# X and y kept tile by tile, front weights cast early, and the long input's second transform stage begun ahead of its gated branch

## The chip, the cores and the metric

The kernel runs on all 8 cores of one Trainium2 chip, four cores on each die. Every core runs the same program on its own data, without talking to the others. The metric is the device time of the slowest core in microseconds (us). The engines of a core are PE (TensorE, matmul), DVE (VectorE), ACT (ScalarE), POOL (GpSimd) and SP (SyncE, which here only issues DMAs); each runs its own instruction list in order and waits on semaphores for the others.

## The reference, cut to what matters

Two inputs go through the same two-layer trunk: `x_prompt` (8 sequences of 2048 tokens, one per core, called slab "p") and `x_sample` (one sequence of 16384 tokens, 2048 per core with a halo, called slab "s"). D_MODEL is 1024.

```python
def mixer_ab(h, w_in, sgu_gain, w_s, b_s, w_out):
    p = h @ w_in
    u = gelu(p[..., :D_A]); v = gelu(p[..., D_A:2 * D_A]); f = p[..., 2 * D_A:]
    v = rmsnorm(v per head, sgu_gain)                     # chunks of 128 tokens
    s = einsum('hpq,bnqhd->bnphd', w_s, vc) + b_s
    a = u * s                                             # the gated branch
    ff = fftn(f, axes=(sequence, within group), norm='ortho').real
    return concat([a, ff]) @ w_out

def trunk(x, ...):                                        # DEPTH = 2
    layer 0: x = x + mixer_ab(rmsnorm(x)); x = x + conv_ffn(rmsnorm(x))
    layer 1: x = x + mixer_c(rmsnorm(x));  x = x + conv_ffn(rmsnorm(x))
    return rmsnorm(x, final_norm)
```

The Fourier transform of the long input runs over all 16384 tokens, so it is made in two stages: stage A transforms along one axis for 128 blocks and stores the result Z in DRAM, stage B and stage P transform along the other and project.

## The kernel before, in words

**Slabs and stages.** Slab "p" is computed whole, then slab "s". Each goes: a front (norm 4, gated branch, transform), the output projection `oab`, a conv FFN (layer 0), mixer C, a conv FFN (layer 1), the final norm (norm 3) and the store of y. The residual stream lives in `XR` (f32, 8 chunks of 128 channels by 2054 columns), cut into the five column tiles of `TT` (412, 411, 411, 411, 409 columns). Norms, linears and stores go tile by tile. In DRAM, x and y lie as [128 partitions, 8 chunks, 2048 (or 2054) columns], so one partition's part of a tile is 8 rows of about 1644 bytes, 8192 bytes apart.

**The order.** It is written out by hand as a list of steps (`front_p`, `front_s`, `after_front`, with the 128 blocks of stage A spread through slab "p"), and every engine walks the same list and issues its own share. `vv`/`uu` are the v and u projections of the gated branch (L1394, L1404), `sp` the spatial product (L1418), `gt` the gate (L1091, L1098), `sq`/`ns`/`rs`/`h` the four steps of an RMS norm (ACT square L756; PE sum L1337; ACT Ln and Exp L768, L770; DVE and POOL products L1011, L1234, L1238). `wp` folds the channel transform into the f weights (L1489, weights `wfT`), `zb` is stage B for one of 64 pairs (L1509, evicted by ACT at L871 and DVE at L1149 in turn), `zh` its halo (L1520), `zp` stage P for four pairs (L1544, evicted at L978 to L982). In slab "s", `front_s` mixes two lists by shares of their planned costs: a, the gated branch (6 tiles of 384 columns), and b, the second stage (64 `zb`, 16 `zp`); a starts a tenth ahead.

**The norm before the front.** Norm 4 has a gain per channel. DVE makes six of the eight chunks of slab "p" with one three-operand instruction (all eight in slab "s"); POOL makes the last two with two instructions each (gain L1234, then root L1238).

**Weights.** All weights come as f32 units of 128 x 1024 by SP (`weights_to`, L613) into `WSTR` (3 buffers), and ACT casts them to bf16 (`cast_to`, L714) into `WBFR` (6 buffers); the v and u weights of the front go to `SCR` instead. A load waits for the cast three units before it. In slab "s" `WBFR` holds the Z pairs (3 buffers of 2) during stage B and `WSTR` the input of stage P.

**SP's queue.** SP issues in program order and stops at each wait: x tile 0 of "p", 12 small constants, x tile 1, weights and x tiles in turn, the table TAB, then weights to the end of "p"; then 4 `wfT` units, the stores of y tiles 0 to 3 of "p" (L633, each after its norm), 8 v and u units for "s", x of "s" (L626, tiles of 384 columns), y tile 4, and the Z pairs (L680) with the later x tiles between.

Of the kernel before, what the change touches and what calls it, by code (L numbers as in the profile page):

```python
# [6 lines left out]
F32 = mybir.dt.float32  # L7
# [6 lines left out]
D = 1024  # L14
# [13 lines left out]
HC = 6  # L28
EPS = 1e-6
# [33 lines left out]
def build_program():  # L63
# [17 lines left out]
    CD_d = din("CD", [128, 3, 128], BF16)
    WA_d = din("WA", [128, 128], BF16)
# [4 lines left out]
    yout = {s: nc.dram_tensor("y_" + s, [128, 8, 2048], F32, kind="ExternalOutput").ap() for s in SLABS}  # L87
# [32 lines left out]
    mask3 = {s: maskt[s][:, 0:48].rearrange("p (c m) -> p c m", c=8) for s in SLABS}  # L120
# [39 lines left out]
    EDG = WSTR[:, 2048:3048].rearrange("p (c n) -> p c n", c=8)  # L160
# [402 lines left out]
    def x_ready(s, n, t):  # L563

        if n == 4:
            return S_xin[t][s]
# [11 lines left out]
    def norm_parts(s, n, t):  # L578

        if (s, n) != ("s", 4):  # L580
            return [(X, *TT[t], 0)]
# [18 lines left out]
    def sp_program(e):  # L600
# [64 lines left out]
        for t in range(4):  # L665
            store("p", t)
# [1068 lines left out]
```

## Time and profile before

| | us |
|---|---|
| median of 3 runs | 3251.68 (3249.41 to 3493.63) |
| the profiled execution | 3250.78 |
| its span, core 3, the slowest | 3249.2 |
| spans of the 8 cores | 3216.8 to 3249.2 |
| busy: PE, DVE, ACT, POOL | 2891.7 (89%), 2132.9, 1881.3, 1199.9 |
| all DMA | 387.51 MB, mean 119 GB/s |

Times below count from the start of core 3's span. A group of rows ending in [x <-E ...] gives how long the engine had been idle before and what it then waited for. "SPq" rows are DMA issues; their length is that of a run of issues with the waits between them, not of the transfers.

### The profile page before, as it was taken

The numbers are of one execution on the slowest core, as the hardware profiler recorded it, in microseconds if no ns is written. First come the engines' busy times: TensorE is split into PE (matmuls) and PEld (weight loads), VectorE is DVE, ScalarE is ACT, GpSimd is POOL, SyncE is SP. The second block draws the span as 40 slices with busy tenths as digits, with TensorE's granted clock in tenths as the row PEclk, the third lists the DMA queues.
The fourth block names the chain that finished last, engine by engine and source line by source line (L and its number), as shares of the span: only waits on it lengthen the run. The fifth ranks groups of instructions, "written<-read, shape, count | busy, mean of one in ns | idle before, by whom it ended". The sixth has DMA issues, their size and how long they took to land.

```text
span 3249.2 us, 59292 instructions; the slowest of 8 cores (3216.8 to 3249.2 us)
## 1 busy us (share of the span) xinstructions
PE 2891.7 (89%) x17700; PEld 1608.6 (50%) x17700; DVE 2132.9 (66%) x3503; ACT 1881.3 (58%) x2697; POOL 1199.9 (37%) x1088
## 2 busy tenths in 40 slices
PE   2789999999989899999818879999999999999994
PEld 1345555554444455555406655555554555555552
DVE  2647768667544776766815437867778557877875
ACT  3446868766565686776624326745645436745742
POOL 2404566665453466666401104312213004312313
PEclk8899999999999999999959989999999999999997
DMA  8022364552455235445496552222221232222117
GB/s 212 27 68 95 129 188 142 172 171 96 136 177 181 89 125 184 145 162 184 81 211 193 167 168 95 81 77 79 71 87 53 69 101 87 72 88 81 67 58 104
DMA packets 140929, 387.51 MB, mean 119 GB/s; under 512 B 13776, under 2 KB 35536, under 8 KB 140496
## 3 DMA queue, kind: packets, MB, share of 16 engines
q1 hardware_dynamic: 103760, 283.03, 29.3%
q10 hardware_dynamic: 36864, 100.68, 9.4%
q8 instruction: 158, 2.59, 0.3%
q14 instruction: 147, 1.20, 0.1%
HBM read 333.33 MB, written 50.33 MB: 118 GB/s over the span
## 4 chain that ended last, share of the span: by engine, by line
PE 66%; DVE 10%; issue 7%; ACT 7%; DMA 6%; POOL 2%; ACTq 1%; SPq 1%; DVEq 0%; POOLq 0%
PE PS L1359 27%; PE PS L1326 24%; PE PS L1375 6%; DVE HR L1011 2%; DMA WSTR<-wpack 2%; PE PS L1544 2%; DVE SCR L1024 2%; DMA Z_s<-SCR 2%; ACT SCR L912 1%; PE PS L1337 1%; DVE SCR L1031 1%; ACT WBFR L714 1%; DMA WBFR<-Z_s 1%; PE PS L1498 1%; PE PS L1394 1%
## 5 line engine op out<-in xcount | busy, mean ns | idle before, releaser
L1359 PE MATMUL PS<-HR,WBFR 128*128 128x413 bf16 (+1 forms) x7040 | 1255.6, 340 | 22.2 <-DVE SCR L1027 19.7
L1359 PEld LDWEIGHTS PS<-HR,WBFR 128*128 128x128 bf16 x7040 | 687.6, 98 | 582.1 <-issue 38.0
L1326 PE MATMUL PS<-BR,WBFR 128*128 128x411 bf16 (+2 forms) x4800 | 866.5, 339 | 47.5 <-ACT WBFR L714 14.5
L1251 POOL TENSOR_TENSOR BR<-SCR 128x411 bf16<-128x411 f32 (+1 forms) x440 | 433.3, 989 | 917.2 <-ACT SCR L743 650.4
L990 DVE TENSOR_TENSOR XR<-PS,XR 128x411 f32<-128x411 f32 (+2 forms) x800 | 459.1, 583 | 364.6 <-PE PS L1326 361.0
L1326 PEld LDWEIGHTS PS<-BR,WBFR 128*128 128x128 bf16 x4800 | 464.2, 98 | 439.9 <-issue 78.2
L714 ACT CAST WBFR<-WSTR 128x1024 bf16<-128x1024 f32 (+1 forms) x408 | 389.6, 988 | 302.2 <-PE PS L1326 260.6
L1271 POOL TENSOR_SCALAR SCR<-SCR,stat 128x1024 bf16<-128x1024 f32 x128 | 365.8, 2858 | 21.9 <-POOL stat L1269 21.9
L1024 DVE SCALAR_TENSOR_TENSOR SCR<-PS,fcw_s,SCR 128x411 f32<-128x411 f32 (+1 forms) x440 | 281.3, 639 | 124.4 <-ACT SCR L781 124.1
L781 ACT ACTIVATE SCR<-PS,fcb_s,fcw_s 128x411 f32<-128x411 f32 (+1 forms) x440 | 303.3, 689 | 96.2 <-PE PS L1359 94.7
L1375 PE MATMUL PS<-HR,WBFR 128*128 128x413 bf16 (+3 forms) x1920 | 349.7, 343 | 9.5 <-DVE XR L990 4.6
L788 ACT ACTIVATE SCR<-PS,fcb_s,fcw_s 128x411 f32<-128x411 f32 (+1 forms) x440 | 301.7, 686 | 48.1 <-PE PS L1359 47.2
L1035 DVE SCALAR_TENSOR_TENSOR SCR<-PS,fcw_s,SCR 128x411 f32<-128x411 f32 (+1 forms) x440 | 284.3, 646 | 50.5 <-DVE SCR L1031 6.0
L1027 DVE SCALAR_TENSOR_TENSOR SCR<-PS,fcw_s,SCR 128x411 f32<-128x411 f32 (+1 forms) x440 | 284.2, 646 | 45.9
L743 ACT ACTIVATE SCR<-SCR 128x411 f32<-128x411 f32 (+1 forms) x440 | 237.8, 541 | 108.4 <-DVE SCR L1027 96.2
L1031 DVE SCALAR_TENSOR_TENSOR SCR<-PS,fcw_s,SCR 128x411 f32<-128x411 f32 (+1 forms) x440 | 280.7, 638 | 3.1 <-ACT SCR L788 2.8
L1375 PEld LDWEIGHTS PS<-HR,WBFR 128*128 128x128 bf16 x1920 | 188.8, 99 | 166.0 <-issue 21.8
L1011 DVE SCALAR_TENSOR_TENSOR HR<-XR,gvec_s,SCR 128x411 bf16<-128x411 f32 (+4 forms) x258 | 199.9, 813 | 68.8 <-ACT SCR L770 68.8
L1234 POOL TENSOR_SCALAR SCR<-XR,gvec_s 128x411 f32<-128x411 f32 (+2 forms) x80 | 126.9, 1586 | 307.2 <-DVE XR L997 307.2
L756 ACT ACTIVATE SCR<-XR 128x3288 bf16<-128x3288 f32 (+4 forms) x51 | 147.3, 2888 | 80.0 <-DVE XR L997 35.4
L1337 PE MATMUL PS<-SCR,onesb 128*128 128x411 bf16 (+3 forms) x408 | 87.2, 360 | 115.9 <-ACT SCR L756 112.7
L912 ACT CAST SCR<-PS 128x1024 bf16<-128x1024 f32 x128 | 128.6, 1005 | 95.7 <-PE PS L1498 52.0
(134 smaller groups left out, 1907.0 us busy)
## 6 DMA issues: line engine op xcount, KB each, us to landing
WSTR<-wpack SPq DMA_DIRECT2D x328, 512.0 KB, 4.4
SCR<-xa_s ACTq DMA_DIRECT2D x128, 512.0 KB, 4.3
WSTR<-wpack SPq DMA_DIRECT2D x96, 384.0 KB, 3.8
Z_s<-SCR ACTq DMA_DIRECT2D x128, 256.0 KB, 3.1
WBFR<-Z_s SPq DMA_DIRECT2D x64, 512.0 KB, 4.9
XR<-xt_s SPq DMA_DIRECT2D x4, 1536.0 KB, 18.3
XR<-xt_p SPq DMA_DIRECT2D x3, 1644.0 KB, 15.3
y_p<-XR SPq DMA_DIRECT2D x3, 1644.0 KB, 30.1
```

The costliest lines, as they stand in the source:

```text
L714: e.copy(out=dst, in_=WST[kk % NST][:, 0:n]).then_inc(S_wbf.s, 1)
L781: e.activation(out=CG[m % 3][:, 0:nout], in_=PS[:, b * 512 + 1:b * 512 + 1 + nout], func=AF.Identity, bias=fb[:, i:i + 1], scale=fw[:, 1, ...
L788: e.activation(out=CV[m % 3][:, 0:nout], in_=PS[:, b * 512 + 513:b * 512 + 513 + nout], func=AF.Identity, bias=fb[:, j:j + 1], scale=fw[:, ...
L990: e.tensor_tensor(out=X[:, o, t0:t0 + tn], in0=bank(lin_bank[key], tn), in1=X[:, o, t0:t0 + tn], op=ALU.add).then_inc(S_le.s, 1)
L1024: e.scalar_tensor_tensor(out=CG[sl][:, 0:nout], in0=PS[:, b * 512:b * 512 + nout], scalar=fw[:, 0, i:i + 1], in1=CG[sl][:, 0:nout], op0=AL ...
L1031: e.scalar_tensor_tensor(out=CV[sl][:, 0:nout], in0=PS[:, b * 512 + 512:b * 512 + 512 + nout], scalar=fw[:, 0, j:j + 1], in1=CV[sl][:, 0:n ...
L1035: e.scalar_tensor_tensor(out=CV[sl][:, 0:nout], in0=PS[:, b * 512 + 514:b * 512 + 514 + nout], scalar=fw[:, 2, j:j + 1], in1=CV[sl][:, 0:n ...
L1251: e.tensor_tensor(out=BIG[:, i % 8, h0:h0 + nout], in0=SG[m % 2][:, 0:nout], in1=CV[m % 3][:, 0:nout], op=ALU.mult).then_inc(S_gm.s, 1)
L1271: e.tensor_scalar(out=XH[u % 2], in0=XA[u % 3], scalar1=rs, scalar2=None, op0=ALU.mult).then_inc(S_an.s, 1)
L1326: ins = e.matmul(bank(b, tn), lhsT=wslot(wkey)[:, w], rhs=BIG[:, r, t0:t0 + tn], start=(j == 0), stop=(j == len(rows) - 1))
L1359: ins = e.matmul(bank(b, hn), lhsT=wslot(wkey)[:, c * 128:(c + 1) * 128], rhs=H[:, c, h0:h0 + hn], start=(c == 0), stop=(c == 7))
L1375: ins = e.matmul(bank(b, n), lhsT=wslot(wkey)[:, c * 128:(c + 1) * 128], rhs=H[:, c, lo:lo + n], start=(c == 0), stop=(c == 7))
```

## The change

1. **Layout.** x and y lie in DRAM tile by tile, each tile one contiguous block with 8 x 412 (411, 409) floats per partition, and so does `XR` on chip (`XT`). "s" is loaded in the five tiles of `TT` as well, so a tile of 384 columns of its gated branch reads two of them; its edge columns go to a place of their own in `HR`. The halo columns of "p" are loaded as zeros.
2. **Constants.** Twelve small loads become three (`CON`, `CONB`, wsT), ahead of x tile 0, as are the first three weights.
3. **Gain.** Norm 4's gain is multiplied into the v, u and f weights while they are cast: two ACT instructions of 512 columns per unit instead of one of 1024. The `h` products become two-operand. DVE makes 5 chunks of "p" and 2 of "s", POOL 3 and 6.
4. **When weights are cast.** In "p": front weights in three steps from the first `sq` on; the first six `oab` units during the `d4` steps. In "s": the v and u weights during the last `dl` linears of "p", before `wfT`.
5. **SP at the change of slabs.** y tiles 0 to 2 are stored, and x tiles 0 and 1 of "s" loaded, around the `wfT` loads.
6. **front_s.** b now starts three tenths ahead.

```diff
-        da, db = 0.0, 0.1 * tb
+        da, db = 0.3 * ta, 0.0
...
-    FRONT_UNITS = {"p": ("wv", "wu", "wf"), "s": ("wfT", "wv", "wu")}
+    FRONT_UNITS = {"p": ("wv", "wu", "wf"), "s": ("wv", "wu", "wfT")}
...
         def x_tile(s, t):
...
+            lo, n = 128 * 8 * TT[t][0], 8 * TT[t][1]
+            if s == "s":
+                e.wait_ge(*S_yst[t]["p"])
+            e.dma_start(out=XR[:, lo // 128:lo // 128 + n], in_=xt[s][lo:lo + 128 * n].rearrange("(p n) -> p n", p=128)
+                        ).then_inc(S_xin[t].s, 16)
...
                 if wplan[kk][0][0:2] == ("oab", "s") and kk < wat["oab", "s", 0, 0] + NST:
-                    e.wait_ge(*S_zpm[15])
-                    e.wait_ge(*S_hd["s", 4, 5])
+                    if m < 2:
+                        e.wait_ge(*S_zpm[14 + m])
...
+        edge_in(0)
+        weights_to(wat["wu", "s", 3])
+        store("p", 0)
+        store("p", 1)
+        x_tile("s", 0)
+        store("p", 2)
+        x_tile("s", 1)
         weights_to(wat["wfT", "s", 3])
...
+        store("p", 3)
+        x_tile("s", 2)
         e.wait_ge(*S_wpm[3, 3])
         e.wait_ge(S_zst.s, S_zst.end)
...
+        for j in range(3):
+            z_pair(j)
+        store("p", 4)
+        x_tile("s", 3)
+        for j in range(3, NPAIR):
+            z_pair(j)
+            if j == 4:
+                x_tile("s", 4)
...
-                e.copy(out=dst, in_=WST[kk % NST][:, 0:n]).then_inc(S_wbf.s, 1)
+                if key[0] in ("wv", "wu", "wf"):
+                    g = 32 + 2 * key[2]
+                    e.activation(out=dst[:, 0:512], in_=WST[kk % NST][:, 0:512], func=AF.Copy, scale=gvec[:, g:g + 1])
+                    e.activation(out=dst[:, 512:1024], in_=WST[kk % NST][:, 512:1024], func=AF.Copy,
+                                 scale=gvec[:, g + 1:g + 2]).then_inc(S_wbf.s, 1)
...
+                    if c[1] and s == "p" and t == 0:
+                        cast_to(wat["wv", "s", 0] + o)
...
+                if s == "p" and st in (("sq", 4, 0), ("sq", 4, 1), ("h", 4, 0, 0)):
+                    cast_to(wat["wv", "p", 0] + {"sq": 2 + 2 * st[2], "h": 7}[st[0]])
+                elif s == "p" and st[0] == "d4" and st[1] in (1, 2) and st[2] == 0:
+                    cast_to(wat["oab", "p", 0, 0] + (1 if st[1] == 1 else 5))
...
-        return 8 if (s, n) == ("s", 4) else HC
+        return HIGH4[s] if n == 4 else HC
```

What moves on the engines is seen in three places. First, SP's queue at the start of the program (y, x and w transfers as "tile <- DRAM tensor"). Before:

```order
L620 DMA XR<-xt_p 128x8x409
L650 DMA gvec_s<-gvec 128x40
...
L650 DMA maskt_s<-mask_s 128x48
L620 DMA XR<-xt_p 128x8x411
L613 DMA WSTR<-wpack 128x1024 x3
L620 DMA XR<-xt_p 128x8x411
L613 DMA WSTR<-wpack 128x1024 x2
L620 DMA XR<-xt_p 128x8x411
L613 DMA WSTR<-wpack 128x1024 x3
```

After:

```order
L642 DMA CON<-con 128x1036
L642 DMA CONB<-conb 128x512
L642 DMA SCR<-wsT 128x512
L611 DMA WSTR<-wpack 128x1024 x3
L618 DMA XR<-xt_p 128x3296
L618 DMA XR<-xt_p 128x3288
L611 DMA WSTR<-wpack 128x1024 x5
L618 DMA XR<-xt_p 128x3288 x2
```

All eight v and u units now stand ahead of x tiles 2 and 3; before, the last three stood behind x tile 3.

Second, SP's queue at the change from "p" to "s". Before:

```order
L613 DMA WSTR<-wpack 128x1024 x4
L633 DMA y_p<-XR 1024x1x409
L633 DMA y_p<-XR 1024x1x411 x3
L613 DMA WSTR<-wpack 128x1024 x8
L636 DMA WSTR<-xe_s 128x1000
L626 DMA XR<-xt_s 128x8x259
L633 DMA y_p<-XR 1024x1x406
L626 DMA XR<-xt_s 128x8x384
L680 DMA WBFR<-Z_s 128x2x1024
```

After:

```order
L629 DMA HR<-xe_s 128x1000
L611 DMA WSTR<-wpack 128x1024 x8
L625 DMA y_p<-XR 128x3296
L625 DMA y_p<-XR 128x3288
L618 DMA XR<-xt_s 128x3296
L625 DMA y_p<-XR 128x3288
L618 DMA XR<-xt_s 128x3288
L611 DMA WSTR<-wpack 128x1024 x4
L625 DMA y_p<-XR 128x3288
L618 DMA XR<-xt_s 128x3288
L639 DMA WBFR<-Z_s 128x2x1024 x3
```

The eight v and u units moved ahead of the stores of y, the four `wfT` units behind three of them and two x tiles.

Third, PE in the front of "s". Before, it begins with v and u (L1394, L1404) and ends with stage B and P (L1509, L1544) ahead of the `oab` linears (L1326). Its last rows:

```order
L1404 MATMUL PS<-HR,SCR 128x384 x8
L1418 MATMUL PS<-wsT_s,SCR 128x128 x4
L1509 MATMUL PS<-HR,WBFR 128x64 x64
L1544 MATMUL PS<-WSTR,HR 128x128 x64
L1509 MATMUL PS<-HR,WBFR 128x64 x32
L1544 MATMUL PS<-WSTR,HR 128x128 x64
L1326 MATMUL PS<-BR,WBFR 128x412 x8
```

After (L1522 is stage B, 16 matmuls per pair, L1557 stage P, L1405 v, L1417 u), from the second norm sum on, and then its last rows:

```order
L1349 MATMUL PS<-SCR,onesb 128x384 x8
L1522 MATMUL PS<-HR,WBFR 128x64 x32
L1405 MATMUL PS<-SCR,HR 128x512 x8
...
L1405 MATMUL PS<-SCR,HR 128x512 x24
L1417 MATMUL PS<-HR,SCR 128x384 x16
L1431 MATMUL PS<-wsT_s,SCR 128x128 x4
L1417 MATMUL PS<-HR,SCR 128x384 x8
L1431 MATMUL PS<-wsT_s,SCR 128x128 x4
L1417 MATMUL PS<-HR,SCR 128x384 x8
L1431 MATMUL PS<-wsT_s,SCR 128x128 x4
L1338 MATMUL PS<-BR,WBFR 128x412 x8
```

Ahead of the first v now stand 21 pairs of stage B and 4 of stage P, and the last two tiles of the gated branch have no stage B or P between their rows.

## Rows read from the trace of the kernel before

**Rows 1.** Busy time, clock and DMA of two stretches, PE first.

```profile
0.00:50.00 50.00, 5.81 (x16) 2.08 (x16) 5.99 (x7) 14.40 (x12) 12.60 (x14) 0.90 0.83 200
1650.00:1700.00 50.00, 2.72 (x8) 1.05 (x8) 5.36 (x16) 14.90 (x13) 0.00 (x0) 0.53 0.82 221
```

**Rows 2.** Timeline of the start: start us, length us, engine, line, work, idle before.

```profile
56.54 1.04 ACT L714 CAST SCR<-WSTR 128x1024 bf16<-128x1024 f32 x1 [10.84 <-DMA WSTR<-wpack]
...
59.98 2.94 ACT L756 ACTIVATE SCR<-XR 128x3288 bf16<-128x3288 f32 x1
60.36 6.89 PE L1394 MATMUL PS<-SCR,HR 128*128 128x512 bf16 x24 [24.30 <-ACT SCR L714]
...
65.17 0.60 ACT L812 ACTIVATE BR<-PS 128x512 f32<-128x512 f32 x1
...
79.57 7.03 PE L1394 MATMUL PS<-SCR,HR 128*128 128x512 bf16 x24 [3.67 <-POOL HR L1238]
...
97.98 6.86 PE L1394 MATMUL PS<-SCR,HR 128*128 128x512 bf16 x24 [3.67 <-POOL HR L1238]
...
101.52 1.28 ACT L812 ACT_TABLE_LOAD   x1 [1.65 <-PE PS L1394]
```

**Rows 3.** PE's waits up to 260 us: total, times, longest.

```profile
PE PS L1394 <- POOL HR L1238: 16.0, 4, 5.0
PE PS L1326 <- ACT WBFR L714: 8.1, 1, 8.1
```

**Rows 4.** Four stretches of 5 us; the last two numbers are DMA share, GB/s.

```profile
1690.00:1695.00 5.00, 0.00 (x0) 0.00 (x0) 4.95 (x16) 0.00 (x0) 0.00 (x0) 0.67 0.97 283
3225.00:3230.00 5.00, 0.00 (x0) 0.00 (x0) 0.00 (x0) 0.00 (x0) 0.00 (x0) 0.50 1.10 122
45.00:50.00 5.00, 0.00 (x0) 0.00 (x0) 0.00 (x0) 0.70 (x1) 0.00 (x0) 0.50 1.00 221
25.00:30.00 5.00, 2.29 (x7) 0.76 (x5) 1.27 (x1) 1.20 (x3) 1.22 (x2) 1.00 0.98 315
```

**Rows 5.** Timeline of the change of slabs.

```profile
1577.80 1.04 ACT L714 CAST WBFR<-WSTR 128x1024 bf16<-128x1024 f32 x1 [3.36 <-DMA WSTR<-wpack]
...
1583.34 2.95 ACT L756 ACTIVATE SCR<-XR 128x3296 bf16<-128x3296 f32 x1 [3.07 <-DVE XR L997]
...
1619.26 1.35 POOL L1238 TENSOR_TENSOR XR<-SCR 128x411 f32<-128x411 f32 x1 [0.21 <-DVE XR L997]
...
1624.40 34.48 SPq L613 DMA_DIRECT2D WSTR<-wpack  x6
...
1635.90 0.59 PE L1489 MATMUL PS<-CDt,WBFR 128*128 128x256 bf16 x2 [0.39 <-DVE HR L1137]
...
1685.31 2.72 PE L1337 MATMUL PS<-SCR,onesb 128*128 128x384 bf16 x8 [48.82 <-ACT SCR L756]
...
1703.00 4.78 PE L1394 MATMUL PS<-SCR,HR 128*128 128x512 bf16 x16
```

**Rows 6.** PE's waits from 1700 to 1935 us.

```profile
PE PS L1509 <- DVE WSTR L1149: 15.8, 6, 3.9
PE PS L1509 <- DMA WBFR<-Z_s: 14.5, 9, 2.9
```

**Rows 7.** Timeline at the end of that front.

```profile
1928.21 30.35 SPq L613 DMA_DIRECT2D WSTR<-wpack  x14
...
1934.42 27.84 PE L1326 MATMUL PS<-BR,WBFR 128*128 128x412 bf16 x150 [6.34 <-ACT WBFR L714]
```

**Rows 8.** The page's DMA issues: KB each, median us to landing.

```profile
WSTR<-wpack SPq DMA_DIRECT2D x328, 512.0 KB, 4.4
...
Z_s<-SCR ACTq DMA_DIRECT2D x128, 256.0 KB, 3.1
...
y_p<-XR SPq DMA_DIRECT2D x3, 1644.0 KB, 30.1
```

**Rows 9.** The stores of y_s: ns min/median/max, first and last start.

```profile
L633 SPq DMA_DIRECT2D y_s<-XR x5: 534/583/3922, 3187.6 to 3220.0; - x5
```

More of the change, by code:

```diff
@@ L35 @@
 UVN = {"p": [0, 1, 2, 3, 4, 4], "s": [0, 1, 2, 3, 4, 5]}
+XNEED = [0, 1, 2, 3, 4, 4]
 UVB = {"p": (0, 1, 5, 7), "s": (0, 1)}
 NPAIR = 64
+CONST = [("gvec", 40), ("gain", 4), ("bias", 512), ("ccw", 24), ("ccb", 8), ("fcw", 264), ("fcb", 88), ("mask_p", 48), ("mask_s", 48)]
+NCON = sum(n for _, n in CONST)
 UNITS = {}
@@ L431, in build_program @@
     every_d = [(g, b) for g in range(4) for b in range(4)]
-    S_const = Sig(nc, "const_in", range(12), 16)
-    S_pool0 = Sig(nc, "pool_memsets", range(6))
+    S_const = Sig(nc, "const_in", range(3), 16)
+    S_pool0 = Sig(nc, "pool_memsets", range(5))
     S_wsT = Sig(nc, "wsT_cast", range(1))
-    S_xin = [Sig(nc, "x_in%d" % t, SLABS if t < 5 else ["s"], 16) for t in range(6)]
+    S_xin = [Sig(nc, "x_in%d" % t, SLABS, 16) for t in range(5)]
     S_edg = Sig(nc, "edges_in", range(2), 16)
@@ L580, in norm_parts @@
         if (s, n) != ("s", 4):
-            return [(X, *TT[t], 0)]
+            return [(XT[t], 0, TT[t][1], 0)]
         lo, hi, i0 = uv_cols(s, t)
-        parts = [(X, lo, hi - lo, i0)]
+        parts = [(XT[k], max(lo, t0) - t0, min(hi, t0 + tn) - max(lo, t0), i0 + max(lo, t0) - lo)
+                 for k, (t0, tn) in enumerate(TT) if t0 < hi and t0 + tn > lo]
         if t == 0:
@@ L649, in sp_program, with z_pair @@
-        for dst, src in consts:
-            e.dma_start(out=dst, in_=src).then_inc(S_const.s, 16)
+        def z_pair(j):
+            if 3 <= j < 7:
+                e.wait_ge(*S_zhm[j - 3])
+            elif j >= 7:
+                e.wait_ge(*S_zbm[j - 3])
+            e.dma_start(out=ZR[j % 3], in_=Zd[j:j + 65:64, 0:128, :].rearrange("r s c -> s r c")).then_inc(S_z[j % 3].s, 16)
+        for dst, src in [(CON[:, :], con_d[:, :]), (CONB[:, :], conb_d[:, :]), (T1, wsT_d.rearrange("q h p -> q (h p)"))]:
+            e.dma_start(out=dst, in_=src).then_inc(S_const.s, 16)
@@ L809, in v_chunk @@
             e.wait_ge(*S_vm[s, T, i])
+            if (s, T, i) == ("s", 0, 0):
+                e.wait_ge(S_zst.s, S_zst.end)
+                e.wait_ge(*S_hp["p", 3, 4])
             if m >= 3:
@@ L1301, in pe_program @@
     def pe_program(e):
-        bank_free = {b: S_pool0[5] for b in range(8)}
+        bank_free = {b: S_pool0[4] for b in range(8)}
         def linear(s, c, o, t):
@@ L1711 @@
     chunks = lambda x: np.ascontiguousarray(x.T.reshape(8, 128, -1).transpose(1, 0, 2))
+    tiles = lambda x: np.concatenate([x[:, :, t0:t0 + tn].reshape(-1) for t0, tn in TT])
+    zeros = np.zeros((HALO, D), f32)
     padded = np.concatenate([np.zeros((128, D), f32), x_sample[0], np.zeros((128, D), f32)], 0)
```

227 lines of the change are left out of this document (99 added, 128 removed).

## The prediction

> **What bounds the kernel now.** I read the page first: PE is busy 89% of the span, but the slices are not even. A table of busy time by stretch shows two holes: in the first 50 us PE works 5.81 us, and from 1650 to 1700 us 2.72 us, with DMA at 200 and 221 GB/s [rows 1]. All edits aim at these two, at their edges, or at the end; from about 260 to 1575 us and from 1935 to 3187 us nothing that PE waits for changes, so the time there stays.
>
> The timeline of the start tells what is late: the last v and u casts wait for weights until 56.54, 10.84 us of it a wait for DMA; PE starts v at 60.36, after 24.30 us of waiting, and the first GELU is at 65.17 [rows 2]. The timeline of the change of slabs shows the same: SP spends 34.48 us on six units from 1624.40, behind four stores of y; PE has its last fold at 1635.90, the norm sum of "s" at 1685.31 after 48.82 us, and v at 1703.00 [rows 5]. The end is a DMA tail: the last store of y_s is issued at 3220.0 [rows 9], the span ends at 3249.2, 29 us later.
>
> **The change part by part.** The sum is made against the profiled execution, 3250.8 us, span 3249.2; the median is 3251.7, the same within 1 us.
>
> *Start.* The first GELU needs x tile 2, since its square stands ahead on ACT. Ahead of and with it come 0.9 MB of constants, 8 units of 512 KB and three tiles of 1644 KB: 10.1 MB. Loads ran between 221 and 315 GB/s in full stretches [rows 4]; I take 285, nearer the upper one, since the twelve small loads and their gaps are gone, so 35.5 us, plus 3 for first issue and landing: tile 2 is there at 38.5. The casts keep step: the first three units land near 10 us, two half casts are about 1.2 us (0.60 for one ACT pass over 512 columns [rows 2]) instead of 1.04 for one, and the last casts end near 35. Square 2.9 and, from the square's end to GELU, 1.7 (2.25 in the trace, with a wait in it): first GELU at 43. Gain 65.2 - 43 = **22**. At 315 GB/s it is 25.5, at 221 GB/s 12.
>
> *Tiles of the front of "p".* PE waits 16.0 us in four pieces for POOL's chunks [rows 3], because each takes two instructions. One each saves about 3.3 us per tile, but ACT is next: from one GELU to the next it has Ln, Exp, a square and two table loads, and ahead of the GELU's table load it idled only 1.65 us in the tile at 97.98 [rows 2]. So I count about 1, 1.5, 1 and 3, **6.5** (bounds 3 and 13).
>
> *oab of "p".* PE waits 8.1 us for the casts [rows 3]. Six units are now cast during d4. ACT's six casts (6 us) fall in a stage where it is under half busy; PE then starts after the last c4 eviction, about 1.5 us in. **6.5** (5 to 8). Were d4 held up by the casts, up to 4 us of it would be lost.
>
> *Change of slabs.* Here something is lost first. Eight units of two half casts now stand in ACT ahead of the square at 1583.34 [rows 5]. With three buffers, a cast starting at 1577.8 [rows 5], a load of 4.4 us [rows 8] and 1.2 us per cast, the eighth ends near 1591.4, 8.1 us late. Some 1.4 us of that PE still covers with linears, so the final norm shifts by 6.7. Next, the `wfT` loads: SP issues them after the store of tile 2, so after 1620.6 + 6.7 = 1627.5 [rows 5], behind 3.3 MB of store and x tile: landed near 1643, cast and folded from 1645, and the fourth unit waits for the first cast. The norm sum of the last tile stands behind the first two folds in PE. I put the last fold at 1657 instead of 1636.5. Then the Z pairs can start, and the x tiles of "s" are on chip, so the 48.82 us hole becomes about 8.
>
> From 1657.5 PE has 21 pairs of stage B and 4 of stage P ahead of the first v. PE work for that is some 31 us, so DMA sets it: 21 pairs of 512 KB and three tiles (y 4, x 3, x 4) are 16 MB; at 283 GB/s [rows 4] 56.5 us: 1714. What is left is 43 of 64 pairs and 4 of 6 tiles, which ran mixed from 1703 to 1928 [rows 5, 7]: two thirds of 225 us, 151: 1865. DVE gives six of its eight chunks per tile to POOL; part of the 15.8 us that stage B waited for DVE could go [rows 6], I keep it for the range. Last, two tiles of the gated branch alone: a tile to the next takes 97.98 - 79.57 = 18.4 us in "p" [rows 2], with the gates behind the last 38 us: 1903. The `oab` weights are loaded and cast in that tail, so the 6.34 us wait before 1934.42 [rows 7] is gone. Gain 1934.4 - 1903 = **31.5**. If the first part were as fast as PE, 25 more; with DVE's waits gone, 10 more; with a slower tail and Z loads, 16 less.
>
> *Stores.* While stores drained, DMA moved 122 GB/s at a share of 1.10 [rows 4], and a tile took 30.1 us to land [rows 8]. These are rows of 1644 bytes at a pitch of 8192. Z's stores, rows of 2048 bytes, land 256 KB in 3.1 us, a load of 512 KB in 4.4 [rows 8], so a store is not slow as such. I take 220 GB/s for tiles in one block, midway between 122 and 315: a tile in 7.6 us. The last store, issued 3220, then lands near 3231. **18** (0 to 21).
>
> The Trainium skill ("DMA: Bandwidth & Descriptors", Specifications) gives 512 bytes as the transfer size from which the line rate is reached. By that, rows of 1644 bytes are no reason for 122 GB/s, a contiguous tile would gain nothing, and the end term would be 0. The same page (Latency and other measured facts) states that a large power-of-two pitch between partitions cuts the rate, and that a contiguous layout restores it; y's pitch is 64 KiB, below the pitches listed there. The trace sides with neither: 2048-byte rows store well, but no row here stores a block.
>
> Smaller: a square of "s" in two pieces costs 0.2 us per tile, hidden behind PE; POOL's six chunks of about 1 us per tile of some 33 us are hidden until the tail, where they are in the 18.4.
>
> Sum: 22 + 6.5 + 6.5 + 31.5 + 18 = 84.5; 3250.8 - 84.5 = **3166**.
>
> **Rivals.**
>
> (A) *Stores stay slow.* For it: all cores store at once there, and 122 GB/s could be what the memory takes from eight writers [rows 4]. Against: Z's stores. Then the end gives 0, and the `wfT` units and x tile 1 come some 10 us later behind the store of tile 2: 84.5 - 18 - 10 = 56.5: 3194, within 2%.
>
> (B) *The second stage alone runs badly and the tail is long.* If the 21 pairs go at the mixed stage's pace (225/64 = 3.5 us per pair, 74 us instead of 56.5), the change of slabs gives 14, all else as forecast: 3183. For it: 14.5 us of PE waits for Z loads even when loads had the gated branch to hide behind [rows 6]. Against: the loads are issued as fast as buffers come free.
>
> (C) *Slower than before.* Place: the same 21 pairs. They share SP's queue with a store and two x tiles of 1.6 MB, and the front of "s" now needs them before anything else. A weight unit of the same 512 KB lands in 4.4 us [rows 8]. If each Z pair took about 20 us, three buffers would give 7 us per pair, 147 us instead of 56.5, 91 us lost and 3257. It decides from 6.5 us per pair on. Against: only three tiles stand among the 21 pairs, 5 MB or some 18 us in all at 283 GB/s.
>
> (D) *Better than forecast.* Blocks of a tile load and store at 300 GB/s or more, and DVE's waits go: start 25, end 21, change of slabs 50: 84.5 + 25 = 110: 3141.
>
> (E) *The change of layout does nothing and the front of "p" is bound by casts.* The v and u casts with two passes, landing one by one, put the first GELU at 52 rather than 43, and stores stay slow: 3203.
>
> **How the numbers follow.** Forecast (within 15 us of 3166) 0.50, D 0.17, B 0.12, A 0.10, E 0.07, C 0.04. The range leaves out C and the outer halves of D and E: 3135 to 3200. The bound of 2%, about what a measurement of this kernel can tell from no change, lies at 3186.6. Faster by more: forecast, D, most of B: 0.76. Within 2%: A, E, the rest of B: 0.20. Slower: 0.04.
>
> **What would show each step.** Start: the first v at about 35 and the first GELU at about 43; if tile 2 lands after 45, the load rate was over-estimated. Front tiles: PE's wait for POOL falls from 16.0 to under 5, and ACT's idle time before each GELU nears 0. oab: no wait for casts over 2 us. Change of slabs: the square of the final norm's tile 0 about 8 us after its mask; the last fold about 20 us later than the shift of the start would have it; stage B ahead of v for some 50 to 60 us with PE waiting for Z loads; the last two tiles of the gated branch 18 us apart; `oab` right behind. Stores: a tile landing in 8 to 10 us, and the span ending about 10 us after the last store's issue. The prediction is wrong if Z pairs land slower than 3 us apart, if stores of blocks run at 130 GB/s as rows did, or if the mixed part, whose two thirds I took over unchanged, runs at another pace with POOL making the chunks.

## The result and the profile after

The changed kernel takes 3203.2 us (median; 3250.6 for the kernel before beside it), a ratio of 0.985, 95% interval 0.983 to 0.987: 47 us less, within the bound of 2%. The forecast was 3166. The profiled execution took 3205.2. In some executions of every kernel here the cores of one die have a lower granted clock and take longer; ratios and traces are taken from the others.

The page of the changed kernel: its head and the engines' line.

```profile
span 3203.6 us, 59385 instructions; the slowest of 8 cores (3178.4 to 3203.6 us)
PE 2898.0 (90%) x17700; PEld 1616.6 (50%) x17700; DVE 2108.2 (66%) x3458; ACT 1884.0 (59%) x2721; POOL 1221.9 (38%) x1154
```

The first stretch of [rows 1] on core 3, and then four more of it, from the final norm of "p" to `oab` of "s"; the columns are those of [rows 1], the last three the granted clock, DMA share and GB/s.

```profile
0.00:50.00 50.00, 15.31 (x56) 6.32 (x56) 7.46 (x9) 26.53 (x31) 5.63 (x14) 0.98 0.89 266
1565.00:1635.00 70.00, 34.98 (x168) 16.86 (x168) 43.05 (x69) 32.67 (x37) 25.77 (x19) 0.74 0.60 199
1637.00:1707.00 70.00, 40.60 (x696) 37.88 (x696) 9.79 (x17) 11.56 (x24) 6.45 (x12) 0.67 0.77 245
1710.00:1858.00 148.00, 117.57 (x1684) 91.98 (x1682) 51.90 (x96) 62.97 (x97) 43.65 (x72) 0.93 0.50 166
1858.00:1906.00 48.00, 31.33 (x220) 17.55 (x216) 25.01 (x43) 17.87 (x28) 16.76 (x26) 0.85 0.09 30
```

The hole at the start is partly filled, 15.31 us of PE work where 5.81 stood. The hole at 1650 is gone as a hole, but what took its place is a long stretch at the lower mean clock (0.67), in which DMA is neither idle nor full.

I follow core 3, the one shown before, from mark to mark (the slowest core of the changed kernel is core 0, 11.7 us behind core 3; 2.4 us of that arise in the front tiles and 7.4 us between `oab` of "p" and the table load).

| stretch, core 3 | before | after | gain | forecast |
|---|---|---|---|---|
| start to the first GELU | 65.2 | 46.7 | 18.5 | 22 |
| front tiles of "p" | 93.6 | 93.0 | 0.6 | 6.5 |
| transforms of "p", to `oab` | 69.2 | 63.9 | 5.4 | 6.5 |
| `oab` to the load of the second stage's first table | 1343.8 | 1339.0 | 4.8 | 0 |
| to the first store of y_p | 28.5 | 39.7 | -11.2 | -6.7 |
| to the last fold | 36.1 | 52.2 | -16.1 | -13.8 |
| to `oab` of "s" | 297.9 | 271.4 | 26.5 | 52 |
| to the last store's issue | 1285.6 | 1280.4 | 5.2 | 0 |
| to the end | 29.2 | 5.6 | 23.6 | 18 |
| sum | 3249.2 | 3191.9 | 57.3 | 84.5 |

The three rows of the change of slabs were forecast to bring 31.5 and brought -0.8. Everything else brought 58 where 53 was forecast. Four readings of the trace show how.

*The front of "p".* PE's waits from 40 to 160 us, answering [rows 3]: total, times, longest.

```profile
PE PS L1431 <- DVE BR L1084: 17.3, 9, 3.3
PE PS L1417 <- ACT BR L818: 11.3, 4, 5.5
PE PS L1405 <- POOL HR L1240: 1.6, 1, 1.6
```

The kernel before has, beside the 16.0 us for POOL, one more such row from its first GELU to the end of its front tiles:

```profile
PE PS L1418 <- DVE BR L1076: 7.3, 9, 2.1
```

The wait for POOL fell from 16.0 to 1.6, as meant, and the tiles are no quicker: PE now waits for the normalised V instead, 17.3 us where it waited 7.3, and 11.3 us for the activations.

*The last fold.* Timeline of core 3, answering [rows 5].

```profile
1551.31 0.72 ACT L712 ACTIVATE SCR<-WSTR,CON 128x512 bf16<-128x512 f32 x1 [6.17 <-DMA WSTR<-wpack]
...
1564.71 2.93 ACT L760 ACTIVATE SCR<-XR 128x3296 bf16<-128x3296 f32 x1
...
1600.70 17.49 SPq L611 DMA_DIRECT2D WSTR<-wpack  x4
...
1616.75 1.04 ACT L716 CAST WBFR<-WSTR 128x1024 bf16<-128x1024 f32 x1 [12.78 <-DMA WSTR<-wpack]
...
1618.04 1.87 PE L1502 MATMUL PS<-CONB,WBFR 128*128 128x256 bf16 x8 [21.46 <-ACT WBFR L716]
```

Eight units in half casts stand in front of the final norm's first square, the first waiting 6.17 us for its load. Then the `wfT` loads, issued behind three stores and two x tiles, arrive 12.78 us after ACT is ready for them.

*The pairs alone.* PE's waits from 1634 to 1910 us on core 3, answering [rows 6].

```profile
PE PS L1522 <- DMA WBFR<-Z_s: 36.3, 16, 9.4
PE PS L1522 <- ACT WSTR L877: 14.1, 6, 6.3
PE PS L1405 <- POOL HR L1240: 6.7, 1, 6.7
PE PS L1338 <- DVE BR L1106: 6.0, 1, 6.0
```

The first V starts 75.3 us after the last fold, where the pairs alone were forecast at 56.5. On the eight cores it is 70 to 75 us. DMA moved 17.5 MB from 1635 to 1710 us, not 16, which makes 233 GB/s, not 283; its share in the stretch from 1637 was 0.77. SP's own waits from 1634 to 1716 us show what held the loads back:

```profile
SPq L638 <- PE PS L1522: 44.5, 15, 5.8
```

SP waited 15 times, 44.5 us in all, for PE to be done with a pair and free its buffer. PE for its part worked 40.60 us in the 70 us from 1637, at a granted clock of 0.67, where the forecast had 31 us for this stretch.

*The tail.* PE's timeline on core 3, answering [rows 7].

```profile
1865.46 3.62 PE L1405 MATMUL PS<-SCR,HR 128*128 128x512 bf16 x16
...
1885.76 8.22 PE L1405 MATMUL PS<-SCR,HR 128*128 128x512 bf16 x24 [6.67 <-POOL HR L1240]
...
1905.85 2.56 PE L1338 MATMUL PS<-BR,WBFR 128*128 128x412 bf16 x7 [6.00 <-DVE BR L1106]
```

The last two gated tiles stand 20.3 us apart, with a wait for POOL's six chunks of the last one, and the last gates cost 6.00 more: 47.7 us behind the last pair, 38 forecast.

### The profile page after: what moved, and what is told of

It is laid out like the page before. It is cut to its first block, busy times and chain, and to the rows that moved or that the text cites. A ratio compares the mean times of both kernels' runs of the same rounds, so it can differ in the third digit from the quotient of the medians.

```text
span 3203.6 us, 59385 instructions; the slowest of 8 cores (3178.4 to 3203.6 us)
## 1 busy us (share of the span) xinstructions
PE 2898.0 (90%) x17700; PEld 1616.6 (50%) x17700; DVE 2108.2 (66%) x3458; ACT 1884.0 (59%) x2721; POOL 1221.9 (38%) x1154
## 3 DMA queue, kind: packets, MB, share of 16 engines
HBM read 333.36 MB, written 50.38 MB: 120 GB/s over the span
## 4 chain that ended last, share of the span: by engine, by line
PE 66%; DVE 10%; ACT 8%; issue 8%; DMA 6%; POOL 1%; ACTq 1%; DVEq 0%; SPq 0%; POOLq 0%
PE PS L1370 27%; PE PS L1338 24%; PE PS L1386 6%; PE PS L1557 2%; DMA WBFR<-Z_s 2%; DVE HR L1019 2%; DMA WSTR<-wpack 2%; DVE SCR L1032 2%; PE PS L1349 2%; ACT SCR L918 1%; PE PS L1417 1%; DVE SCR L1039 1%; ACT WBFR L716 1%; DMA Z_s<-SCR 1%; PE PS L1511 1%
## 5 line engine op out<-in xcount | busy, mean ns | idle before, releaser
L1032 DVE SCALAR_TENSOR_TENSOR SCR<-PS,CON,SCR 128x411 f32<-128x411 f32 (+1 forms) x440 | 281.4, 640 | 128.6 <-ACT SCR L784 128.4
L784 ACT ACTIVATE SCR<-PS,CON 128x411 f32<-128x411 f32 (+1 forms) x440 | 303.0, 689 | 99.6 <-PE PS L1370 97.7
L791 ACT ACTIVATE SCR<-PS,CON 128x411 f32<-128x411 f32 (+1 forms) x440 | 301.6, 685 | 49.8 <-PE PS L1370 48.9
L1043 DVE SCALAR_TENSOR_TENSOR SCR<-PS,CON,SCR 128x411 f32<-128x411 f32 (+1 forms) x440 | 284.4, 646 | 45.9
L1035 DVE SCALAR_TENSOR_TENSOR SCR<-PS,CON,SCR 128x411 f32<-128x411 f32 (+1 forms) x440 | 284.3, 646 | 45.9
L1039 DVE SCALAR_TENSOR_TENSOR SCR<-PS,CON,SCR 128x411 f32<-128x411 f32 (+1 forms) x440 | 280.9, 638 | 2.8 <-ACT SCR L791 2.6
L1247 POOL TENSOR_SCALAR SCR<-XR,CON 128x411 f32<-128x411 f32 (+2 forms) x80 | 125.9, 1573 | 297.1 <-DVE XR L1001 297.1
L760 ACT ACTIVATE SCR<-XR 128x3288 bf16<-128x3288 f32 (+11 forms) x55 | 147.4, 2687 | 59.4 <-DVE XR L1001 31.2
L909 ACT ACTIVATE SCR<-SCR 128x1024 bf16<-128x1024 f32 x128 | 135.3, 1057 | 76.2 <-ACT SCR L918 72.7
L1019 DVE SCALAR_TENSOR_TENSOR HR<-XR,CON,SCR 128x411 bf16<-128x411 f32 (+2 forms) x180 | 151.5, 886 | 9.0 <-ACT SCR L773 9.0
## 6 DMA issues: line engine op xcount, KB each, us to landing
XR<-xt_p SPq DMA_DIRECT2D x3, 1644.0 KB, 15.8
```

The lines of the kernel that those rows point to most:

```text
L784: e.activation(out=CG[m % 3][:, 0:nout], in_=PS[:, b * 512 + 1:b * 512 + 1 + nout], func=AF.Identity, bias=fb[:, i:i + 1], scale=fw[:, 1, ...
L791: e.activation(out=CV[m % 3][:, 0:nout], in_=PS[:, b * 512 + 513:b * 512 + 513 + nout], func=AF.Identity, bias=fb[:, j:j + 1], scale=fw[:, ...
L1032: e.scalar_tensor_tensor(out=CG[sl][:, 0:nout], in0=PS[:, b * 512:b * 512 + nout], scalar=fw[:, 0, i:i + 1], in1=CG[sl][:, 0:nout], op0=AL ...
L1039: e.scalar_tensor_tensor(out=CV[sl][:, 0:nout], in0=PS[:, b * 512 + 512:b * 512 + 512 + nout], scalar=fw[:, 0, j:j + 1], in1=CV[sl][:, 0:n ...
L1043: e.scalar_tensor_tensor(out=CV[sl][:, 0:nout], in0=PS[:, b * 512 + 514:b * 512 + 514 + nout], scalar=fw[:, 2, j:j + 1], in1=CV[sl][:, 0:n ...
```

## Experiments

Each changes the kernel after, unless said otherwise. Figures of the trace are core 3's where no other is named; the ratio is to the kernel before on the same chip.

### What made the stores slow

Four kernels place y differently; a fifth and sixth shift its pieces. First, y in rows of 2048 elements, as before, all else as changed:

```
-e.dma_start(out=yout[s][lo:lo + 128 * n].rearrange("(p n) -> p n", p=128), in_=XR[:, ...])
+e.dma_start(out=yout[s][:, :, a - HALO:b - HALO], in_=XT[t][:, :, a - t0:b - t0])
```

> The changed kernel (3203) with y in memory as it was before, rows of 2048 elements, and everything else as changed. Theory 1 (the speed of the stores is the layout's): the last stores take some 29 us from issue to landing again instead of 5.3, 23.7 us at the end, and at the slab change the five stores of 30 us hold the inputs behind them; 3203 + 24 at the least = 3227, up to 3250 with the slab change. Theory 2 (the stores are quicker because they stand less close together): 3203 within 5.

Ratio 1.0002 (0.9986 to 1.0018). **The whole net gain of the change hangs on how y is stored.** In the traces 18 us of it are at the end (23.6 us from the last store to the end of the slowest core, 5.6 in the changed kernel), and 22 at the change of slabs (first table load to `oab` of "s" 385.1 instead of 363.3 us). Without it, everything else in the change together brings nothing: on core 3 `oab` of "p" starts 29.7 us earlier than in the profiled kernel before (which ran on another chip, where it takes 12 us more), and 22.6 us are lost again between the table load and `oab` of "s".

Next the complement, the kernel before with y alone kept tile by tile in memory:

```
-e.dma_start(out=yout[s][:, :, lo - HALO:hi - HALO], in_=X[:, :, lo:hi])
+y = yout[s][1024 * t0:1024 * (t0 + tn)].rearrange("(p c n) -> p c n", p=128, c=8)
+e.dma_start(out=y, in_=X[:, :, t0:t0 + tn])
```

> The kernel before, with y alone kept tile by tile in memory, so that each partition of a tile is written to one stretch of 13 KB there. On chip it still lies in rows of 1644 bytes; nothing else is changed. Theory 1 (the place in memory is what made the stores slow): the last store lands 5 to 8 us after its issue instead of 29, 22 us at the end, and the loads behind the four stores of the slab change come earlier, 20 us or more there: ratio 0.987 or below. Theory 2 (the block on chip, and with it the larger pieces, is what made them quick): last store still over 20 us, ratio 0.995 or more.

Ratio 1.0093 (1.007 to 1.0115): slower than before. My theory 1 fell. The pieces were still 1644 bytes, and the five last stores still drained at 120 to 150 GB/s. Theory 2 had the sign but not the reason, as the next runs show. On core 3 SP was held 45.5 us over the eight loads behind the stores, 40.2 in the kernel before; why this place in memory is worse than the old one, I did not follow further. The DMA view of the last stores, first of this kernel, then of the changed one (GB/s by fortieth of the stretch; packets; issue to landing):

```profile
GB/s 0 0 0 0 0 0 7 0 0 4 0 0 197 148 145 128 151 122 138 149 137 127 124 128 124 126 139 134 137 135 123 112 149 169 223 137 149 96 23 0
DMA packets 5204, 8.46 MB, mean 92 GB/s; under 512 B 80, under 2 KB 5200, under 8 KB 5200
```

```profile
GB/s 0 0 0 95 419 352 433 433 8 0 0 219 418 405 432 229 27 13 0 216 432 432 432 216 0 216 432 432 432 216 0 0 0 0 215 430 430 430 215 0
DMA packets 722, 8.44 MB, mean 216 GB/s; under 512 B 80, under 2 KB 80, under 8 KB 80
...
y_s<-XR SPq DMA_DIRECT2D x3, 1644.0 KB, 5.3
```

Same bytes; 5200 packets or 720. Is it the number of pieces, their place or their length? Stores of 384 columns to multiples of 1536 bytes (7% of y is left out in this and the next three kernels, of each of which there is one execution to compare):

```
+e.dma_start(out=yout[s][:, :, 384 * t:384 * t + 384], in_=XT[t][:, :, 0:384])
```

> The changed kernel with y in rows of 2048 elements again, but each store writes only 384 of a tile's 409 to 412 columns, to places that begin at multiples of 1536 bytes: 7% of y is left out, and the pieces are 1536 bytes at whole multiples of 512 instead of 1644 at odd ones. 5120 pieces as before. Theory 1 (the number of pieces costs): still 110 to 170 GB/s while the last stores drain, last store some 20 us from issue to landing, end near 3235. Theory 2 (pieces that begin and end off a boundary cost): 300 GB/s or more, last store within 8 us, end near 3200.

And the same pieces with nothing 8192 bytes apart:

> As the kernel with whole multiples of 1536 bytes, and y tile by tile in memory, so that nothing lies 8192 bytes apart; 7% of y is left out, on chip the rows are still 1644 bytes apart. Theory 1 (the number of pieces costs): 110 to 170 GB/s, last store some 20 us. Theory 2 (the boundary costs): 300 GB/s or more, within 8 us, here and in the kernel with rows. Theory 3 (the distance of 8192 bytes in memory costs, on top of odd boundaries): quick here, slow there.

And the first of these two, moved by 3 and by 16 elements (`384 * t + 3`, `384 * t + 16`):

> As the kernel whose stores write rows of 1536 bytes to multiples of 1536, but every piece begins 12 bytes later in memory; 7% of y is left out. Same number, length and distance of pieces. Theory 1 (where a piece begins and ends in memory costs): 110 to 170 GB/s while the last stores drain, last store some 20 us from issue to landing, as with 1644-byte rows. Theory 2 (it was the length, 1644 against 1536, no multiple of a power of two): 350 GB/s and 6 to 7 us as with the whole multiples.

> The same with pieces that begin 64 bytes later in memory, not 12. Theory 1a (a boundary of 512 bytes is what counts): as slow as 12 bytes off, 110 to 170 GB/s, 20 us. Theory 1b (a boundary of 64 bytes or less is enough): 350 GB/s, 6 to 7 us. Theory 2 (the length counts, not the place): 350 GB/s here and with 12 bytes off.

The share of DMA time and the time to landing, in this order: multiples of 1536 bytes, 12 bytes off, 64 bytes off.

```profile
q1 hardware_dynamic: 5200, 7.86, 61.5%
...
y_s<-XR SPq DMA_DIRECT2D x5, 1536.0 KB, 6.6
```

```profile
q1 hardware_dynamic: 5200, 7.86, 69.9%
...
y_s<-XR SPq DMA_DIRECT2D x5, 1536.0 KB, 28.7
```

```profile
q1 hardware_dynamic: 5200, 7.86, 54.2%
...
y_s<-XR SPq DMA_DIRECT2D x5, 1536.0 KB, 8.2
```

The stretches shown, each on the slowest core, are 38, 78 and 49 us long, so one piece takes 0.615 x 16 x 38 / 5200 = 72 ns, 168 ns and 82 ns of one DMA engine. Over the eight cores, the large pieces alone, it is 69 to 78, 168 to 185 and 69 to 84 ns. The three kernels take 3199, 3240 and 3200 us, the one with nothing 8192 bytes apart 3194 (6.0 us to landing). The number of pieces is the same in all, so it isn't that; the length is the same, so it isn't 1644 against 1536; the distance of 8192 bytes makes 5 us at most. What is left is where a piece begins (and ends) in memory: 12 bytes off costs 96 ns more per piece; 64 bytes off costs 10 ns, which is no more than the cores differ among themselves. So theory 2 of the two runs with whole multiples is right, theory 1 of the run with 12 bytes and theory 1b of the run with 64. The rows of 1644 bytes began at multiples of 4 bytes and took 0.704 x 16 x 75.7 / 5200 = 164 ns each in the kernel with y in rows.

The changed kernel has 640 large pieces instead of 5120, and each of them begins at a multiple of 32 bytes (13152, 13184 or 13088 bytes after the one before). Which of the two makes it quick was not separated. By the 96 ns above, as an estimate, pieces off a boundary would cost it 128 x 96 / 16 ns, 0.8 us per store, so the smaller number would be enough by itself.

How fine the boundary is, the kernel before with y tile by tile lets one guess. Its first tile has pieces of 1648 bytes, which begin and end at multiples of 16 bytes, every other one not at a multiple of 32; its second has pieces of 1644 bytes. Core 3, the first tile of y_s (9 us), then the second (the next 9 us):

```profile
q1 hardware_dynamic: 1040, 1.69, 52.5%
...
y_s<-XR SPq DMA_DIRECT2D x1, 1648.0 KB, 7.1
```

```profile
q1 hardware_dynamic: 811, 1.33, 87.8%
...
y_s<-XR SPq DMA_DIRECT2D x1, 1644.0 KB, 16.5
```

That is 73 ns per piece and then 156. The first tile lands in 7.1 to 8.1 us on four cores, in 9.9 on a fifth, and in 15 to 17 on the three that begin last; 12 bytes off, the first tile takes 12.6 us or more on all eight. So multiples of 16 bytes seem to be enough. No run was made for it, and how much the other cores stored at the same time is not held equal here.

### Who leads at the change of slabs

The gated branch first, by a tenth, as before:

```
-        da, db = 0.3 * ta, 0.0
+        da, db = 0.0, 0.1 * tb
```

> The changed kernel (3203) with one thing of it undone: the long input's second stage no longer leads; the gated branch leads by the tenth that it had in the kernel before. Theory 1 (the lead costs time): in the changed kernel the pairs alone take 65 to 70 us at 282 GB/s with TensorE busy 58%, and none of that shortens the mixed part enough. Without the lead the gated branch's first V group starts right behind the last fold, near 1655 instead of 1716, and from there the mixed part takes what it took in the kernel before, 1934.4 - 1703.0 = 231 us for all 64 pairs, so that the linear of the branches starts near 1887 instead of 1916: 3203 - 30 = 3173. Theory 2 (the front is bound by the bytes of the Z pairs, whoever leads): the 64 pairs and their neighbours need the same 270 us from the last fold to the linear, 3203 within 5. Theory 3 (the lead is what kept the slab change from getting worse, as forecast): 3225 or more.

Ratio 0.981 (0.976 to 0.986), profiled at 3166.7. Last fold to `oab`: 243.0 instead of 271.4 us; on the eight cores 241 to 248, 244.5 in the mean, instead of 260 to 271, 267.7 in the mean. The first V starts 14 us after the last fold. Theory 1 is right, and the other two fall: the lead cost 23 us in the mean of the cores, 28 on this one. The ratio alone would not have told it, since its interval reaches that of the changed kernel. The lead costs at both ends (core 3): last fold to first V 75.3 us with it and 14.1 without, first V to last pair 148.4 and 222.8, last pair to `oab` 47.7 and 6.1. PE's waits in that stretch, answering the ones above:

```profile
PE PS L1522 <- DVE WSTR L1157: 16.3, 6, 4.5
PE PS L1522 <- DMA WBFR<-Z_s: 16.1, 9, 5.4
PE PS L1522 <- ACT WSTR L877: 8.2, 7, 3.5
```

PE works 187.7 us in this stretch, at a granted clock of 0.90, and 192.4 in the changed kernel's, at 0.85. The order gave PE hardly less to do, but less to wait for: the wait for Z loads falls from 36.3 to 16.1, since the gated branch fills it, which is 20 of the 28 us.

### The weights behind the stores

```
-        weights_to(wat["wu", "s", 3])
+        weights_to(wat["wfT", "s", 2])
         store("p", 0)
```

> The changed kernel (3203) with the first three loads of the folded spectral weights issued ahead of the first store of the slab, not behind the third. Theory 1 (the folds wait for these loads, which stand in one queue behind 8.2 MB of stores and inputs): the 14.6 us that ScalarE waits for the load ahead of the first fold go, the last fold ends near 1631 instead of 1646, the pairs start 15 us earlier, and all of it reaches the end: 3188. Theory 2 (what bounds this stretch is the bytes, and the same stores and inputs then stand ahead of the pairs): the fold comes earlier but the time from there to the linear grows by as much, 3203 within 4.

```profile
1604.52 1.03 ACT L716 CAST WBFR<-WSTR 128x1024 bf16<-128x1024 f32 x1
...
1605.80 1.87 PE L1502 MATMUL PS<-CONB,WBFR 128*128 128x256 bf16 x8 [8.57 <-ACT WBFR L716]
```

First store to last fold: 39.2 instead of 52.2 us, 39 to 40 on all cores; last fold to `oab` 268.3 instead of 271.4, in the mean of the eight cores 268.3 and 267.7. So nothing is given back: theory 1. The ratio alone, 0.9855 (0.979 to 0.992) over two executions, could not have told it.

```
-        weights_to(wat["dl", "p", 1, 3])
+        weights_to(wat["wv", "s", 2])
         e.wait_ge(*S_uv["p", 1, NFC - 1, 4])
```

> The changed kernel (3203) with the first three loads of the next slab's front weights issued ahead of SP's wait for the last up projection, so that they have landed when ScalarE comes to them. Theory 1 (the final norm is late by the casts and their loads): the 6.3 us wait of ScalarE for the first load goes, the first square of the final norm starts near 1568 instead of 1574, all stores come 6 us earlier: 3197. Theory 2 (the queue behind the stores is what counts, and is full anyway): the square comes earlier but the last fold does not, 3203 within 3.

From the load of the second stage's first table to the first store it takes 36.3 instead of 39.7 us (35.9 to 38 on eight cores, 39.6 to 41.5 in the changed kernel), and the last fold, counted from the same load, 3.4 us earlier: theory 1, though smaller than 6.3; the other casts still wait for their loads. Ratio 0.984, not told from 0.985.

### The tail

```
-HIGH4 = {"p": 5, "s": 2}
+HIGH4 = {"p": 5, "s": 5}
```

> The changed kernel with one number changed: of the eight normalised chunks of a tile of the long input, VectorE makes five and GpSimd three, instead of two and six. Theory 1 (the tail of two gated tiles is long because GpSimd makes six chunks one after the other): the 6.7 us that TensorE waits for GpSimd ahead of the last tile's V go; last pair to linear 39 to 41 us instead of 46 to 48, and the mixed part unchanged near 148 to 152. Theory 2 (VectorE is the tight one there): the tail is shorter but the mixed part grows by as much or more.

```profile
1883.26 6.71 PE L1405 MATMUL PS<-SCR,HR 128*128 128x512 bf16 x24 [2.56 <-POOL HR L1240]
...
1901.45 1.87 PE L1338 MATMUL PS<-BR,WBFR 128*128 128x412 bf16 x5 [5.62 <-DVE BR L1106]
```

Last pair to `oab`: 41.8 instead of 47.7 us; first V to last pair 149.5 instead of 148.4. On the eight cores the tail is 40.4 to 42.1 us instead of 46.1 to 47.7. Theory 1: POOL's six chunks cost the tail 6 us, and in the mixed part VectorE had room. The one execution took 3218.6 us as a whole; its slowest core is 14 us later than the same core of the changed kernel already at `oab` of "p", which this edit does not touch, so that time says nothing about it.

### The front of "p"

```
-                out += root(T + 1) + ([("sq", 4, T + 2)] if T < 3 else [])
+                out += root(T + 1)
+            tile = uv_tile("p", T)
+            if T < 3:
+                tile.insert(UVT["p"][T][1], ("sq", 4, T + 2))
```

> The changed kernel with one step of the front of the prompt moved: ScalarE squares the tile after next behind the V activations of a tile, not ahead of them. Theory 1 (the front's tiles follow each other on a loop through ScalarE's inverse root, its square, its activation, then VectorE, GpSimd and TensorE, so that the waits for GpSimd that were taken away hid no more than that loop): the square of 2.9 us leaves the loop in three tiles, and first GELU to fourth-step transform goes from 93 to 95 us to about 86. Theory 2 (the loop is set by what comes behind the activations, or by TensorE's clock): it stays at 92 to 95. Time at the end: 8 us less by the first, the same by the second.

ScalarE's timeline on core 3: square, table load of the inverse root, table load and first GELU of the next tile.

```profile
42.91 2.93 ACT L763 ACTIVATE SCR<-XR 128x3288 bf16<-128x3288 f32 x1
50.31 1.28 ACT L774 ACT_TABLE_LOAD   x1 [2.40 <-PE PS L1352]
...
52.87 1.28 ACT L821 ACT_TABLE_LOAD   x1
54.16 0.60 ACT L821 ACTIVATE BR<-PS 128x512 f32<-128x512 f32 x1
...
69.35 0.60 ACT L821 ACTIVATE BR<-PS 128x512 f32<-128x512 f32 x1
```

GELU follows GELU after 15.2 us; in the changed kernel it was 46.69, 65.20, 83.21, so 18.5 and 18.0. The front tiles take 83.9 us instead of 93.0, and the first GELU comes at 39.0 instead of 46.7, since it no longer waits for the third x tile. Theory 1: the loop is what sets the pace of the front. The one execution took 3182.7 us where the kernel before takes 3246, a ratio of 0.980 against 0.985.

### Together

The three edits at the change of slabs (order, both early loads), then those with the moved square, then these with the lead halved (`0.05 * tb`):

> The changed kernel with the three edits together: gated branch first, folded weights loaded ahead of the stores, first front weights loaded early. Theory 1 (they act in different places and add up: the order gave 23 us between the last fold and the linear, the earlier weights 14.5 us ahead of the first fold, the early front weights 4 us ahead of the first store): 42 us less than the changed kernel, which stands at 0.985 of the kernel before; ratio 0.972, some 3148 where the kernel before takes 3238.5. Last fold to linear 246 us, first store to last fold 39.5 us. Theory 2 (the bytes of the slab change are the bound, so an earlier fold only makes the pairs wait longer): ratio 0.977 or more, and last fold to linear 255 us or more.

> The three edits at the slab change together with the square moved behind the V activations. Theory 1 (places that do not share a resource add up): three edits gave a ratio of 0.972, the moved square brings the prompt's linear from 198 to 204 us to 184 to 187, 16 us or 0.5%: ratio 0.967, some 3140 where the kernel before takes 3246. Theory 2 (what is gained ahead of the slab change is lost there, as nearly all of the start's gain was in the changed kernel): ratio 0.971 or more.

> The version with all four edits, and the gated branch's lead halved from a tenth to a twentieth of its work. Theory 1 (the 35 us in which the last pairs run alone behind the last V are the same loss as the lead was, at the other end): last V to linear 34 to 37 instead of 40.6, last fold to linear 243 instead of 247, ratio 2 to 4 us lower than with a tenth, no more than the measurement can just tell. Theory 2 (pairs that come earlier wait for their loads, since stores and inputs stand in front): linear within 2 us or later.

The three edits: ratio **0.9724** (0.9708 to 0.9739), faster than both kernels and just what the sum of the parts said; first store to last fold 39.9, last fold to `oab` 244. With the square: 0.9728 (0.9688 to 0.9769), with executions at 3142, 3141 and 3161 where the kernel before took 3239. In the trace `oab` of "p" starts at 183.9 and `oab` of "s" at 1843.9, 62 us ahead of the changed kernel, and the sum of the parts was 0.967, which lies just outside the interval, while 0.972 lies in it: by the time, theory 2 is the nearer one. The traces say otherwise: in the mean of the eight cores `oab` of "p" starts 14 us earlier than with the three edits, `oab` of "s" 13 us and the end 12 us. But the two ran on different chips, on which the kernel before took 3246 and 3239 us, so whether the square's 14 us all arrive stays open. Half the lead: last V to `oab` 36.6 instead of 43.2 us, so the lone pairs at the far end are fewer, but last fold to `oab` 242.4 instead of 246.5, in the mean of the cores 244.3 and 244.8, and the same 3142: no difference that I can tell.

## Why the prediction missed

It was 37 us too low, 3 us outside its range. By its own steps:

- *Start, 22: right in kind, 18.5.* Tile 2 was squared at 42.43 instead of 38.5. 10.1 MB there by 42.4 us, with the same 3 us for issue and landing, is 256 GB/s in the mean, not 285. The rate of a full queue was not what was off: from 5 to 25 us DMA moved 295 GB/s. "The casts keep step" was: with three buffers SP waits for casts between its weight loads, 29.5 us in all up to 45 us, so it issued tile 2 only at 30.28, and from 25 to 30 us DMA stood at a share of 0.62 and 194 GB/s.
- *Front tiles, 6.5: wrong, 0.6.* I said that POOL's wait would fall and that ACT is next, but still counted a gain. The moved square shows that the tiles follow a loop through ScalarE: inverse root, square, table load, GELU, then VectorE and TensorE. The wait for POOL hid inside that loop; taking it away changed only PE's label for the wait.
- *`oab` of "p", 6.5: right, 5.4.*
- *Casts ahead of the final norm, -6.7: right in kind, -11.2.* I timed the loads by the kernel before, where the first had landed; here they queue behind the tables, and the early load gives 3 to 4 us back.
- *Last fold, -13.8: right, -16.1.* The run with the early loads shows that 13 of these were never needed.
- *The pairs alone, 56.5: this is the step that failed most, 75.3 to the first V.* The price was a full queue at 283 GB/s. But with three buffers the next pair's load is issued only when a buffer comes free (SP waited 44.5 us for that), and DMA had a share of 0.77. "The loads are issued as fast as buffers come free", which I held against rival B, is what made them slow. This is rival B's pace (it had 74 us) in place of mine. And the larger mistake lay behind it: I compared the lead with nothing, not with the same early x tiles and no lead. The run without the lead is 23 us better in the mean of the cores.
- *Mixed part, 151: right, 148.4.*
- *Tail, 38: wrong, 47.7.* The distance of two tiles was taken from "p", where POOL makes two chunks of a tile; with six it is 20.3, and the last gates stand behind it. The run with three chunks for POOL gives 6 of the 9.7 back.
- *Stores, 18: right in kind, 23.6 (18 against the run with rows).* 220 GB/s was the middle of two bounds; it was 430, above the upper bound of 315 that I had from a row. Rival A, slow stores, would by the run with rows have given no change at all, not 3194. Its reason, that eight writers are too many for the memory, fell too: in the runs with 1536-byte pieces the same eight cores store the same number of pieces, and only where these begin decides between mostly 110 to 200 and 350 to 380 GB/s.

Against the profiled 3205.2 the forecast is 39 us short: 32.3 at the change of slabs, 10.5 in the front's three steps, 11.7 because another core than this one is the slowest, less 5.6 at the end and 10 in the two long bodies, of which I had expected nothing and whose cause I did not look for.

The Trainium skill ("DMA: Bandwidth & Descriptors", Specifications), which I weighed at the stores, has the line rate from 512 bytes on. The runs agree where pieces of 1536 bytes begin at a multiple of 64 bytes (350 to 380 GB/s at multiples of 512, and 82 ns a piece 64 bytes off) and not where they begin 12 bytes off.

## To carry to other kernels

Before a store's price is taken for granted, look at the bytes at which its pieces begin in memory, not only at their length: pieces that began 12 bytes off a boundary cost twice and more. When work is moved to lead, price it against the best order of the same parts, not against the old kernel, and take a stretch's DMA rate from how many loads can be in flight there. And a wait that goes away is worth something only if its engine is on the loop that sets the pace: follow the loop from one tile's mark to the next, and move something that stands in it.

## What the runs showed of the hardware

Stores from all eight cores in pieces of 1536 bytes: 72 ns of a DMA engine per piece at multiples of 512 bytes, 82 ns with 64 bytes off, 168 ns with 12 bytes off; 1644-byte pieces at multiples of 4 bytes 164 ns. In tiles of 13 KB per partition a core stored at 430 GB/s. Loads of the same 1644-byte rows were no slower than loads in blocks: a tile of xt_p landed in 15.3 us before and in 15.8 us after, each among other loads of the queue, and the start of the kernel before reached 315 GB/s with them [rows 4]. The Trainium skill ("Collectives: The Full Stack", Rules for kernel authors) asks, for collectives, for buffers aligned to 32 bytes, to keep the hardware from reading, modifying and writing. The run with 12 bytes off and the one with 64 bytes off agree with it, for stores of a plain kernel. The first tile of the kernel before with y tile by tile does not: 1648-byte pieces at multiples of 16 bytes took 73 ns. That the memory is read first is not shown: the profile counts 333.36 MB read from HBM with 12 bytes off as with multiples of 512. No run was made at 16 or 32 bytes off.
